# Moving the state decay and the SSD masks of a hybrid decoder step to GpSimd

**Profiler page.** The page is one execution under the profiler, slowest core; times in us unless marked ns, Lnnn a source line. Parts: engine busy times, 40 slices in busy tenths (PEclk is TensorE's granted clock), DMA queues, the critical chain, the costliest instruction groups (busy, mean ns, idle before and its releaser), DMA issues.

```text
span 1565.1 us, 20776 instructions
## 1 busy us (share of the span) xinstructions
PE 1505.6 (96%) x7551; PEld 1277.4 (82%) x7551; DVE 794.0 (51%) x1662; ACT 442.8 (28%) x986; POOL 113.9 (7%) x152
## 2 busy tenths in 40 slices
PE   6999898899999999999999999999799999999996
PEld 5787587788888888888888888888588888888885
DVE  3410897715768778777755000114655555563422
ACT  3121413614646545555534110001111111100002
POOL 1000111001101101110101600000000000000000
PEclk8999898999999999999999999999799999999998
DMA  7102013122453454345236432222112222203301
GB/s 224 44 24 82 13 55 110 51 83 83 140 171 113 130 161 144 108 139 149 88 116 226 145 108 81 81 81 76 59 55 94 95 81 81 81 21 103 119 1 55
DMA packets 159842, 151.43 MB, mean 97 GB/s; under 512 B 12138, under 2 KB 150922, under 8 KB 158234
## 3 DMA queue, kind: packets, MB, share of 16 engines
q1 hardware_dynamic: 152642, 134.28, 27.2%
q0 software_dynamic: 2816, 8.39, 1.8%
q10 hardware_dynamic: 4320, 7.87, 1.7%
HBM read 137.38 MB, written 13.37 MB: 96 GB/s over the span
## 4 chain that ended last, share of the span: by engine, by line
PE 91%; DVE 4%; ACT 2%; DMA 2%; issue 1%; DVEq 0%; SPq 0%; ACTq 0%; POOLq 0%; POOL 0%
PE ps L475 48%; PE ps L1207 25%; PE ps L1223 4%; PE ps L795 2%; PE ps L1056 1%; PE ps L1050 1%; PE ps L945 1%; DVE ssm_o L1816 1%; PE ps L828 1%; PE ps L511 1%; PE ps L503 1%; DVE xn L558 1%; PE ps L1053 1%; PE ps L956 1%; DMA ring<-in_w_ssm_br 1%
## 5 line engine op out<-in xcount | busy, mean ns | idle before, releaser
L475 PE MATMUL ps<-xn,ring 128*128 128x260 f32 (+1 forms) x2752 | 627.7, 386 | 5.8 <-ACT work L1344 1.9
L475 PEld LDWEIGHTS ps<-xn,ring 128*128 128x128 f32 (+1 forms) x2752 | 518.2, 190 | 88.4 <-issue 3.8
L475 PE MATMUL ps<-ssm_o,ring 128*128 128x260 f32 x512 | 114.6, 383 | 1.1 <-DMA ring<-in_w_ssm_br 1.1
L475 PEld LDWEIGHTS ps<-ssm_o,ring 128*128 128x128 f32 x512 | 96.4, 190 | 15.8 <-issue 1.4
L1207 PE MATMUL ps<-uT,ring 128*128 128x260 f32 x352 | 84.8, 384 | 0.0
L1963 DVE SCALAR_TENSOR_TENSOR work<-work 128x512 f32<-128x512 f32 x96 | 67.5, 767 | 25.2 <-ACT work L1472 25.2
L1207 PEld LDWEIGHTS ps<-uT,ring 128*128 128x128 f32 x352 | 67.4, 191 | 10.5
L1613 ACT ACTIVATE work<-ps 128x260 f32<-128x260 f32 x30 | 11.6, 388 | 194.5 <-PE ps L1207 194.5
L1608 ACT ACTIVATE work<-ps 128x260 f32<-128x260 f32 x30 | 11.6, 387 | 175.2 <-PE ps L1223 88.6
L2187 DVE TENSOR_TENSOR work<-ps,work 128x260 f32<-128x260 f32 x30 | 12.9, 429 | 91.0 <-PE ps L1207 91.0
L475 PE MATMUL ps<-uT,ring 128*128 128x260 f32 x256 | 56.9, 383 | 0.4 <-DVE uT L2124 0.4
(11 more groups left out here) (432 smaller groups left out, 2214.2 us busy)
## 6 DMA issues: line engine op xcount, KB each, us to landing
ring<-in_w_in SPq DMA_DIRECT2D x34, 1024.0 KB, 5.0
ring<-in_w_ffn_gate SPq DMA_DIRECT2D x11, 1024.0 KB, 5.1
ring<-in_w_ffn_up SPq DMA_DIRECT2D x11, 1024.0 KB, 5.1
ring<-in_w_in SPq DMA_DIRECT2D x16, 512.0 KB, 7.9
work<-in_state_ssm SPq DMA_DIRECT2D x16, 512.0 KB, 7.8
work<-sample_rows SPq DMA_DIRECT2D x8, 1024.0 KB, 4.6
out<-work SPq DMA_DIRECT2D x16, 512.0 KB, 4.2
ring<-in_w_ssm_br SPq DMA_DIRECT2D x8, 1024.0 KB, 9.6
```

Source lines behind the costliest of these rows:

```text
L475: mm = pe.matmul(ps[0:m, 2 * pair + h, 0:TH], lhs[k], rhs[k][:, h * TH:(h + 1) * TH], start=(k == 0), stop=(k == len(lhs) - 1))
```

**Starting point.**

| | before |
|---|---|
| median of 3 runs, us | 1567.01 (1566.61 to 1571.22) |
| the profiled execution's own time, us | 1567.01 |
| span of its trace, us | 1565.1 |
| mean granted TensorE clock | 0.977 |
| PE busy | 1505.6 us, 96% |
| PE weight load busy | 1277.4 us, 82% |
| DVE busy | 794.0 us, 51% |
| ACT busy | 442.8 us, 28% |
| POOL busy | 113.9 us, 7% |

**Reference program.**

```python
# prompt, in chunks of 128 tokens
L = exp(where(tri, seg, -inf))
CB = einsum('bclgn,bcsgn->bclsg', C_c, B_c)
y_diag = einsum('bclsg,bclsgr,bcsgrp->bclgrp', CB, L, xdt)
def chunk_step(h, inp):
    Bk, Ck, xk, ak = inp
    y_off = einsum('blgn,bgrpn,blgr->blgrp', Ck, h, exp(ak))
    h_new = h * exp(ak[:, -1])[..., None, None] + einsum(
        'blgn,blgr,blgrp->bgrpn', Bk, exp(ak[:, -1:] - ak), xk)
    return h_new, y_off
# sampled tokens
h = h * exp(dtt * A)[..., None, None] + einsum('bgrp,bgn,bgr->bgrpn', xt, Bt, dtt)
```

**Modification.** The decay of `st` moves from ACT (sixteen 128x128 activations with a scale) to POOL (two 128x1024 products with a broadcast factor), behind the small convolution. The seven masks of a group move from DVE to POOL, in order of the chunks, behind the state products. The semaphores and those who wait for them stay as they were.

```diff
@@ ACT, group @@
-                act.wait_ge(S("state_in"), 32 * g + 32)
-                for j in range(2):
-                    for b in range(NB):
-                        ins = act.activation(st[:, j, b, :], st[:, j, b, :], ACT.Copy,
-                                             scale=dAs_all[:, bass.ds(2 * g + j, 1), b:b + 1].rearrange("p o b -> p (o b)"))
-                    ins.then_inc(S("st_decayed"), 1)
@@ DVE @@
-            def masked(g, c):
-
-                v.wait_ge(S("E_ready"), 4 * g + c + 1)
-                m = M2[:, c % 2, :].rearrange("p (r l) -> p r l", l=P)
-                v.tensor_tensor(m, m, CBm[:, c:c + 1, :].broadcast_to((P, 4, P)), ALU.mult).then_inc(S("M_ready"), 1)
-                if c:
-                    x = Cx2[:, c % 2, :].rearrange("p (r l) -> p r l", l=P)
-                    v.tensor_tensor(x, x, xc[:, 3:4, c * P:(c + 1) * P].broadcast_to((P, 4, P)),
-                                    ALU.mult).then_inc(S("M_ready"), 1)
@@ DVE, group @@
-                v.wait_ge(S("CBm_ready"), g + 1)
-                masked(g, 0)
                 search(g, 1)
-                masked(g, 1)
                 search_found(g, 1, 4)
                 for c in range(4):
                     v.wait_ge(S("y_done"), 4 * g + c + 1)
...
-                    if c < 2:
-                        masked(g, c + 2)
@@ POOL, group @@
+                g.wait_ge(S("state_in"), 32 * i + 32)
+                for j in range(2):
+                    dA = dAs_all[:, bass.ds(2 * i + j, 1), :].rearrange("p o b -> p (o b)")
+                    g.tensor_tensor(st[:, j], st[:, j], dA.unsqueeze(2).broadcast_to((P, NB, NS)),
+                                    ALU.mult).then_inc(S("st_decayed"), 1)
+                for c in range(4):
+                    g.wait_ge(S("CBm_ready"), i + 1)
+                    g.wait_ge(S("E_ready"), 4 * i + c + 1)
+                    m = M2[:, c % 2, :].rearrange("p (r l) -> p r l", l=P)
+                    g.tensor_tensor(m, m, CBm[:, c:c + 1, :].broadcast_to((P, 4, P)), ALU.mult).then_inc(S("M_ready"), 1)
+                    if c:
+                        x = Cx2[:, c % 2, :].rearrange("p (r l) -> p r l", l=P)
+                        g.tensor_tensor(x, x, xc[:, 3:4, c * P:(c + 1) * P].broadcast_to((P, 4, P)),
+                                        ALU.mult).then_inc(S("M_ready"), 1)
```

**After the run.** Slower: a run takes 2.5% more time than it did.

The kernel became slower: 1607.51 us (1606.71 to 1610.08) against 1568.69 us before in the same comparison, a ratio of 1.0249 (95% interval 1.0227 to 1.0272). The span of the trace grew from 1565.1 to 1609.0 us, by 43.9 us. 40.7 us of it lie in the group loop: TensorE's products that add up the counts of the key search (L1011) run from 339.23 to 788.00 us before and from 342.56 to 832.00 us after. 3.3 us lie ahead of the first of them, where the two kernels are alike, and what follows the last takes the same time within 0.3 us.

A forecast was written before the change was run, and what follows sets the result against it. The prediction took TensorE to bound the group loop, busy 54.83 of 55 us. With no stall on POOL's results, the sum was 8 groups times 0: 1567 us, no change, range 1563 to 1574 us.

The forecast's parts named there:

- TensorE bounds the loop, so what leaves DVE and ACT earns nothing: Group loop: TensorE busy 54.83 of 55 us; moving 4.77 us of ACT and seven 0.68 us DVE masks per group gains nothing.
- POOL's speed: 1.28 us for a mask, 2.55 us for a state product: Estimated POOL time per 128x512 mask and per 128x1024 state product, 14 us per group in all.
- POOL is in time; the last chunk keeps 0.9 us to spare: Last chunk's two POOL masks end about 743.4, TensorE starts at 744.36; the other three chunks have 1.5 to 2.7 us left.
- No stall, so the sum is zero: TensorE never waits for POOL's results, so the change costs 8 groups times 0.
- The way to slower, "POOL's masks take twice as long beside DVE's work", 1596 us: Masks above 1.7 us stall the last chunk; about 3.6 us per group over three chunks, 29 us; slower overall 0.16.
- the eight POOL additions: Eight 128x520 tensor-tensor instances on POOL, 1297 to 1326 ns each beside a busy DVE, cited against masks taking twice as long.

**Why the prediction was wrong.**

The main cause of the measured 2.5%: while a large POOL product that reads SBUF runs, a DVE operation with two SBUF inputs is held until it is through, and TensorE, which had next to no slack to DVE, waits for it. Two products on POOL whose result nobody used, added to the kernel before, made it 1.5% slower (1592.11 against 1569.77 us), just as the state decay alone on POOL did (1593.17 us); three buffers that POOL filled with zeros in the same place changed nothing (1569.22 us). A POOL copy, which reads SBUF and does not compute, held DVE too: a multiply-add that began under one took 1.10 instead of 0.75 us.

This is what the Trainium skill says in "SBUF — State Buffer", section "Who interferes with whom": DVE's second input comes through a read interface that it shares with GpSimd, so a DVE instruction with two SBUF inputs contends with a GpSimd instruction that reads SBUF, and not with one that only writes. This case's runs agree with both halves: the silu products take 1456 ns on average with the two products on POOL and 697 ns with the fills.

Point by point:

- **TensorE bounds the loop, so what leaves DVE and ACT earns nothing.** Right. With the state decay alone on POOL a group takes 58.13 us, and with the decay left on ACT and two unused products on POOL 58.14 us, so the 38 us that left ACT are worth nothing. What left DVE was not measured by itself.
- **POOL's speed: 1.28 us for a mask, 2.55 us for a state product.** Right for the masks (1.31 and 1.28 us), a little long for the products (2.32 us).
- **POOL is in time; the last chunk keeps 0.9 us to spare.** Right: its last mask ended 1.04 us before TensorE came, and in the whole trace one weight load waited once for a mask, 0.3 us.
- **"No stall, so the sum is zero."** Here it failed. The sum held only those who wait for POOL's results. The engine that works beside POOL had no term. DVE's four silu products of a group, which the change did not touch, took 5.89 us instead of 2.77 us; before the change they ended 0.62 us ahead of the TensorE transposes that need them (707.45 and 708.07), so TensorE now waits about 2.5 us per group. The three comparisons of the key search went from 0.72 to 2.87 us, and TensorE waits another 0.93 us per group for the counts that are made from them. Where the clock held, a group took 55.50 us before, 58.13 us with the state decay alone on POOL, 56.70 us with the masks alone and 59.34 us with both. The two parts, 2.63 and 1.20 us, make up the whole 3.84 us within 0.01 us.
- **The way to slower, "POOL's masks take twice as long beside DVE's work", 1596 us.** It looked for the interference on the wrong engine. POOL's records stay at 1.3 us; DVE's got longer. And I argued it away with the eight POOL additions that all last 1.30 us beside a busy DVE. DVE was not even busy all that time: beside the addition of 750.72 to 752.02 it idled until 751.38. The DVE instruction that then began had the answer in the trace before the change: of the ninety-six multiply-adds of the convolution on DVE, the usual one takes 739 ns, and the one that starts at 751.4 takes 1182:

```profile
L1963 DVE SCALAR_TENSOR_TENSOR work<-work x96: 721/739/1182, 362.5 to 759.2; 128x512 f32<-128x512 f32 x96
```

```profile
L1963 DVE SCALAR_TENSOR_TENSOR work<-work x1: 1182/1182/1182, 751.4 to 751.4; 128x512 f32<-128x512 f32 x1
```

  (Minimum, median and maximum in ns, the start in us; the second answer is cut to 750 to 752 us.) Seven of the ninety-six begin under such an addition and take 1140 to 1182 ns. They lift the mean to 767 ns, which stood on the page.

- **The clock.** It was not in the sum at all. Behind a TensorE wait of about 2.5 us the granted clock falls to the 1.2 GHz level for a few microseconds. In the whole change it did so seven times in eight groups, six times behind that wait and once behind the longest wait for the counts (1.70 us, in the first group). At 564 to 568 us the clock is 0.59, and the next 32 matmuls take 8.22 instead of 7.28 us and the two small steps before them 2.12 instead of 1.48 us: about 1.6 us for this fall.

A fall made a group 1.1 to 1.7 us longer: with the state decay alone on POOL the groups behind one are 59.2 to 59.7 us long against 58.13 us, in the whole change 60.7 to 61.0 against 59.34.

The parts add up in the traces: between the first and the last product with which TensorE adds up the counts the state decay alone lost 25.4 us, the masks alone 10.4 us, together 35.8 us; the whole change lost 40.7 us. The rest of 4.9 us is about what three more falls of the clock cost (seven in the trace of the whole change, four with the state decay alone, none in the loop with the masks alone). The medians, which hold every stage of the kernel, say the same more roughly: 23.4, 11.7 and 39 us. Why the clock falls behind one such wait and not behind another stays open: with the unused products it fell in one group of eight, and with the masks alone it did not fall behind a wait of 2.02 us.

**What to carry to other kernels.**

Before work goes to POOL, ask not only whether POOL delivers in time, but which DVE operations run beside it, whether they have two inputs in SBUF, and how much slack TensorE has behind them; a DVE operation that begins under a large POOL product is to be priced until the end of that product plus nearly its own time (silu ended 0.56 us behind the product and takes 0.70 us alone). The trace of the kernel before can answer it: look for a DVE group whose maximum or mean stands out, and see what POOL does at its start. A wait put into a TensorE that was gapless costs more than the idle time of its matmuls: here 1.20 us for 0.93 us and 2.63 us for 2.49 us, and now and then 1.1 to 1.7 us more for the clock.

**What the runs showed of the hardware.**

- A 128x520 silu product on DVE, 0.70 us alone, lasts up to 2.39 us under a 2.32 us POOL product, and a 128x136 comparison of 0.30 us lasts 1.37 us under a 1.31 us mask. They end a fixed time after the POOL instruction: silu 0.56 us, a comparison 0.16 us, the decay of `hT` (0.42 us alone) 0.28 us. The record of the POOL instruction hardly changes (a mask takes 1.26 to 1.38 us). But a POOL copy that takes 0.62 us alone took 0.92 us where a DVE multiply-add with two SBUF inputs was running as it began.
- Not every overlap holds: a comparison that had begun 0.05 us before the mask kept its 0.30 us, and the small convolution's 128x32 products on POOL (0.58 to 0.81 us each) left the 128x512 multiply-adds beside them at 0.72 to 0.74 us.
- A reduction on DVE (one SBUF input) kept its 580 ns beside a POOL mask, and a fill of 128x1024 on POOL (948 ns) held nobody.
- TensorE's granted clock fell from 1.00 to 0.50 behind about 2.5 us of idleness, at the earliest as work began again and at the latest 1.9 us after, and was back at 1.00 within about 6 us of that beginning. With waits of the same length it did so in one, four or six groups of eight. It fell once behind a wait of 1.70 us, and did not behind one of 2.02 us.
